# The order of a row set and a tile's difference in VectorE's steps of the dense pass

**Trace summary.** How to read it: one execution, slowest core, us unless ns; L and a number is a source line. 1 busy time by engine, 2 the same in 40 slices (tenths; PEclk the granted TensorE clock), 3 DMA queues, 4 the chain that set the end, 5 groups by cost and what they waited for, 6 DMA issues and landing times.

```text
span 3578.2 us, 56358 instructions
## 1 busy us (share of the span) xinstructions
PE 3309.2 (92%) x24502; PEld 2875.3 (80%) x24502; DVE 2863.5 (80%) x3396; ACT 1037.7 (29%) x1127; POOL 968.7 (27%) x516
## 2 busy tenths in 40 slices
PE   8999999899889997787999898999999999999997
PEld 6889987788668886643888887888888888888886
DVE  3875544499899769966699767888998999999996
ACT  2552223111023001100000433334434444444443
POOL 0000000012421332223122002344454545455450
PEclk9999999999999999898999999999999999999998
DMA  3442225588889997689788568899999999999995
GB/s 136 142 142 88 88 77 200 203 333 314 301 327 335 397 415 260 228 318 385 291 311 335 213 244 332 313 384 381 387 394 370 378 392 393 390 387 397 394 394 215
DMA packets 177271, 1071.92 MB, mean 300 GB/s; under 512 B 16257, under 2 KB 49153, under 8 KB 49409
## 3 DMA queue, kind: packets, MB, share of 16 engines
q0 software_dynamic: 73728, 536.90, 38.6%
q1 hardware_dynamic: 100992, 514.64, 37.7%
q10 hardware_dynamic: 2304, 16.78, 1.1%
HBM read 1047.29 MB, written 20.97 MB: 299 GB/s over the span
## 4 chain that ended last, share of the span: by engine, by line
PE 49%; DVE 33%; DMA 9%; issue 6%; ACT 3%; POOL 1%; DVEq 0%; SPq 0%; ACTq 0%
PE bank L699 11%; DVE gath L1374 7%; DVE acc L1380 6%; PE bank L735 4%; PE bank L997 4%; PE bank L999 4%; PE bank L998 4%; DMA gath<-in_peer_u,pick_i 3%; PE bank L960 3%; PE bank L695 2%; PE bank L969 2%; PE bank L971 2%; PE bank L970 2%; PE bank L696 2%; PE bank L697 2%
## 5 line engine op out<-in xcount | busy, mean ns | idle before, releaser
L1903 POOL DMA_INDIRECT gath<-in_peer_v,pick_i x256 | 639.5, 2498 | 902.7 <-DVE acc L1380 795.3
L699 PE MATMUL bank<-hT,ring 128*128 128x256 f32 (+1 forms) x3680 | 809.6, 380 | 6.2 <-ACT hT L1102 3.0
L699 PEld LDWEIGHTS bank<-hT,ring 128*128 128x128 f32 x3680 | 694.4, 190 | 111.0 <-ACT hT L1102 3.2
L1903 POOL DMA_INDIRECT gath<-in_peer_u,pick_i x256 | 329.0, 1285 | 1629.4 <-DVE dots L1374 886.4
L1374 DVE CUSTOM_DVE_ANT_0 gath<-gath,h 128x2048 f32<-128x2048 f32 x256 | 583.9, 2291 | 92.5 <-DMA gath<-in_peer_u,pick_i 87.0
L1380 DVE SCALAR_TENSOR_TENSOR acc<-gath,gates,acc 128x2048 f32<-128x2048 f32 x256 | 600.3, 2345 | 7.2 <-DMA gath<-in_peer_v,pick_i 4.4
L969 PE MATMUL bank<-h_r,S_r 128*128 128x256 f32 x1664 | 472.5, 284 | 31.2 <-DVE ring_r L1815 9.2
L970 PE MATMUL bank<-hT_r,S_r 128*128 128x256 f32 x1664 | 469.6, 282 | 0.0
L997 PE MATMUL bank<-S_r,yT_r 128*128 128x512 f32 x1024 | 406.1, 397 | 43.4 <-DVE S_r L1830 15.8
L999 PE MATMUL bank<-S_r 128*128 128x512 f32 x1024 | 403.1, 394 | 0.0
L1815 DVE TENSOR_TENSOR ring_r<-ring,S_r 128x2048 fp32r<-128x2048 f32 x142 | 324.2, 2283 | 47.4 <-ACT S_r L1314 47.4
(11 more groups left out here) (313 smaller groups left out, 5355.8 us busy)
## 6 DMA issues: line engine op xcount, KB each, us to landing
ring<-in_w_in SPq DMA_DIRECT2D x96, 1024.0 KB, 5.0
ring<-in_peer_uT SPq DMA_DIRECT2D x84, 1024.0 KB, 9.6
ring<-in_peer_v SPq DMA_DIRECT2D x78, 1024.0 KB, 8.1
ring<-in_wq SPq DMA_DIRECT2D x64, 1024.0 KB, 6.4
ring<-in_w_out SPq DMA_DIRECT2D x32, 1024.0 KB, 6.1
ws<-in_peer_v SPq DMA_DIRECT2D x24, 1024.0 KB, 8.0
ws<-in_peer_uT SPq DMA_DIRECT2D x22, 1024.0 KB, 10.7
S<-in_peer_v SPq DMA_DIRECT2D x22, 1024.0 KB, 8.0
```

The lines of the kernel that those rows point to most:

```text
L699: mm = pe.matmul(banks[i % 4][:, 0:n], ring[:, slot, k * P:(k + 1) * P], rhs(k), start=(k == 0), stop=(k == KT - 1))
L1903: pool.indirect_dma_start(gath[:, slot, :], None, A[("peer_u", "peer_v")[table]], bass.IndirectOffsetOnAxis(ap=pick_i[:, b, k:k + 1], axis ...
```

**Old kernel.**

| | before |
|---|---|
| time, median of three | 3570.17 us |
| the profiled execution's own time | 3580.05 us |
| its span | 3578.2 us |
| PE busy | 3309.2 us (92%) |
| DVE busy | 2863.5 us (80%) |
| ACT busy | 1037.7 us (29%) |
| POOL busy | 968.7 us (27%) |
| HBM, read and written | 299 GB/s over the span |

**Reference program.**

```python
act = jax.nn.gelu(jnp.einsum('pd,pkd->pk', xt, u)) * gt    # u = the 128 picked rows of u_tab
out = jnp.einsum('pk,pkd->pd', act, vv)                    # vv = the same rows of v_tab
x   = x + peer_ffn(h2, ...)
```

**Patch.** In VectorE's loop over the tiles, the row sets due in a step are divided: the first (or the only one) now stands ahead of the difference for the tile two ahead, after `sum_up`; the second one, in steps that have two, stays where both stood, behind the gelu, the gates and `x2_split_lo`. Nothing is added or left out, and no other engine's list is changed.

```diff
                 if (kind, j) == ("V", GROUP - 1):
                     sum_up(g)
+                due = rows_in_segment(t // GROUP, j, GROUP)
+                rows(due - due // 2)
                 if t + SPLIT_AHEAD < len(TILES):
                     tile_split_lo(t + SPLIT_AHEAD)
                 if kind == "U" and j % 2:
...
                 if X_SPLIT <= t < X_SPLIT + 4:
                     x2_split_lo(t - X_SPLIT)
-                rows(rows_in_segment(t // GROUP, j, GROUP))
+                rows(due // 2)
                 if (kind, g, j) in ACT_SPLIT_AT:
                     act_split_lo(ACT_SPLIT_AT.index((kind, g, j)))
```

**Forecast.** Three close limits: in 800 us TensorE busy 772.20, VectorE 740.94, transfers at 0.98. Terms of 5 to 7, about 2 and about 1 us gave 8 to 10 off 3570, about 3561; predicted 3562 us, range 3547 to 3575.

**Effect.** Change in run time: -0.33%.

| | before | after |
|---|---|---|
| time, median of 12 runs each | 3574.16 us | 3567.44 us |
| ratio of the times, 95% interval | | 0.9967 [0.9954, 0.9981] |
| the profiled execution's own time | 3580.05 us | 3564.78 us |
| its span | 3578.2 us | 3562.9 us |
| PE busy | 3309.2 us (92%) | 3306.3 us (93%) |

The kernel became 0.33% faster (0.19% to 0.46%), which is 11.8 us of 3574. No engine's busy time moved by more than 3 us except GpSimd's.

A forecast was written before the change was run, and what follows sets the result against it.

The forecast's parts named there:

- the place that was named for most of the gain: After a V group, where TensorE's next tile needs `sum_up`, which stood behind a row set: 5 to 7 us.
- `sum_up` and `act_split_lo` come one row set earlier in VectorE's list, and the difference loses no place in the alternation: In VectorE's list: both come 2.35 us earlier, while row sets and differences go on alternating.
- `sum_up` comes sooner, so TensorE starts up to 2.35 us sooner: After a V group: with `sum_up` ahead of the row set, TensorE's next tile starts up to 2.35 us sooner.
- VectorE's 14.4 us of idle time before the pair's first gelu should go: After `sum_up`: VectorE has one set more to do before that gelu, so 14.4 us idle in 11 places should go.
- The transfers are nearly full, so I count a third to a half, 5 to 7 us: After V groups: only a third to a half of the 14.4 us idle time counted, 5 to 7 us.
- About 2 us at the entry to V0, about 1 at V15: Between gates and `act_split_lo`: one set moves away, saving about 2 us at V0 and 1 at V15, perhaps partly hidden.
- The way to be slower: Earlier row sets delay tile loads or differences: 1 us lost per some 14 group pairs, about 3584 us; slower chance 0.14.

**Why the prediction was right.**

The change was forecast to bring 8 us, to 3562 us, faster with a chance of 0.52; it brought 11.8 us (of the two medians of 12 runs; ratio 0.9967, interval 0.9954 to 0.9981), with a median of 3567.44 us where the kernel before had 3574.16 beside it. Direction and size held, and so did the place that was named for most of the gain. How the change works on VectorE's list was told wrong in one step, and the measure taken for the size was a poor one.

**The main cause.** After each V group of eight tiles VectorE adds two PSUM banks into the residual (`sum_up`, line 1856), and TensorE's next U tile needs them. Before, VectorE did a row set of 2.35 us between the last difference of a tile ahead of `sum_up` and `sum_up` itself; now that row set is done ahead of the difference. VectorE often has to wait for ScalarE's high part before a difference anyway (78.2 us in all, in 37 places), and work put ahead of such a wait delays nothing. From the start of that difference to `sum_up` it was mostly 4.47 us and is 2.21. Three kernels show that this place matters. The kernel before with `sum_up` alone moved ahead of the row set took 3566.97 us against 3577.53, ratio 0.9971 (0.9959 to 0.9984), 10.4 us. The kernel after with `sum_up` put behind the next row set took 3573.34 us, about 3.6 us less than before (ratio 0.9990, 0.9975 to 1.0005), and TensorE waited 10.9 us for it in 8 places. The kernel before with `sum_up` moved behind a difference and the step's row sets took 3659.15 us, 80 us more, and TensorE waited 79.1 us for it in 13 places. In the first of the three `sum_up` has one row set fewer ahead of it in the list than in the kernels before and after, and in the second one more, so they show the cause and its direction but do not divide the 11.8 us exactly.

**"`sum_up` and `act_split_lo` come one row set earlier in VectorE's list, and the difference loses no place in the alternation": this step did not hold as put.** The change moves the row set of a step from behind the difference to ahead of it, and both places lie behind `sum_up` and ahead of `act_split_lo`. So each of these two has the same row sets and differences ahead of it as before, and it is the differences, the gelus and the gates that have one row set more ahead. `sum_up` comes sooner only in time, against the tiles that TensorE works on, and only where VectorE's list is held up by a wait in front of the difference. What was concluded from the step, 2.35 us sooner, was met all the same: 2.3 us in most places.

**"`sum_up` comes sooner, so TensorE starts up to 2.35 us sooner": right.** TensorE's wait for line 1856 fell from 5.8 us in five places (8.5 in seven by its weight loads) to 0.5 in one (0.9 in one). "Up to" matters: where TensorE is still in its V tile, as at 2844 us, it starts no sooner.

**"VectorE's 14.4 us of idle time before the pair's first gelu should go": this step did not hold as put.** It fell to 11.0 us in the profiled execution of the kernel after (6.6 with only `sum_up` moved). I had taken it for the measure of the gain; the nearer one was TensorE's own wait, together with how close to a wait its other starts were.

**"The transfers are nearly full, so I count a third to a half, 5 to 7 us": the size is not refuted, its reason is not borne out.** With `sum_up` alone moved the gain was 10.4 us, with an interval of 5.7 to 14.7 us that still takes in most of the forecast term; in the two profiled executions 7.1 us arose between the entries to V0 and V15. No run shows that the transfers take back a half or more. The DMA share stood at 0.98 and is 0.99 now, and the bytes went from 388 to 393 GB/s in the same window of 800 us; 1% of the 1240 us from 2240 to 3480 us is already 12 us. One thing was left out of the sum, TensorE's granted clock, and it is small. It fell to 0.57 for four microseconds behind the 3.17 us wait of the kernel before and stayed full behind the 0.52 us wait of the kernel after, but such stretches turn up in other places. Added up over 2240 to 3480 us in windows of 4 us, the missing clock comes to 15.4 us before and 13.6 us after, so about 2 us.

**"About 2 us at the entry to V0, about 1 at V15": the places were right, the total is not resolved.** At V0 TensorE's idle time fell from 8.40 to 6.92 us, 1.5 of the 2.35, since `act_split_lo` then waits 0.70 us for ScalarE. At V15 2.45 us went between the gates and the first product. With these two row sets moved alone the kernel took 3573.65 against 3577.53 us, ratio 0.9994 (0.9982 to 1.0005).

**The way to be slower, row sets asked for a step sooner pushing tile loads back or standing in front of the difference that TensorE needs, shows in small waits and not in the time.** VectorE's wait for fetched rows went from 4.4 us in 10 places to 5.1 in 11. TensorE's waits for differences rose from 35.7 to 38.0 us by its multiplications, and from 36.1 to 43.7 by its weight loads, most of it at V tiles (`ws_r` on line 997, from 4.4 to 9.4). Against that stand 5.3 us less for `sum_up` and 5.7 less for `act_split_lo`. Single late tiles occur in both kernels (ScalarE waited 14.24 us for one at 2752 us before, 13.18 us for one at 3390 us after), and they may be why the two profiled spans differ by more than the medians.

**What to carry to other kernels.**

In an engine that runs its list in order, look for short instructions that another engine needs, and at what long instruction stands between them and the wait that last held the list up: here 0.68 us of addition stood behind a row set of 2.35 us that could be done ahead of that wait. Swapping a regular pair of instructions does nothing to that pair, as they alternate anyway; what it changes is which of the two the rarer work follows. Write the list out before and after and count, since "comes sooner" in time need not mean "stands sooner" in the list. A near tie (the next engine starts within a microsecond of the release, wait or no wait) is a sign as good as a wait, and moving the suspect later shows how tight it is: here that cost 2.2%, where the gain to be had was 0.3%.

**What the runs showed of the hardware.**

A wait in front of a U tile can cost TensorE more than its length. In the kernel with the late `sum_up`, the granted clock was 0.72 and 0.63 (0.5 is 1.2 GHz, 1.0 is 2.4 GHz) in the windows around one of its restarts, and full again from 2908 us on. The columns of the first fence are the window and its length, the busy us of TensorE, its weight loads, VectorE, ScalarE and GpSimd, then the granted clock, the DMA share and GB/s; the second fence is TensorE in order of time:

```profile
2897.00:2904.00 7.00, 0.74 (x4) 0.28 (x2) 6.59 (x5) 3.73 (x2) 1.26 (x2) 0.72 1.02 422
2904.00:2908.00 4.00, 3.94 (x22) 3.94 (x23) 4.00 (x4) 0.00 (x0) 0.61 (x1) 0.63 1.00 418
2908.00:2912.00 4.00, 4.00 (x36) 4.00 (x35) 1.06 (x1) 0.63 (x1) 0.94 (x1) 1.00 1.02 403
```

```profile
2904.06 0.58 PE L969 MATMUL bank<-h_r,S_r 128*128 128x256 f32 x1 [6.32 <-DVE S L1856]
2904.44 0.42 PE L970 MATMUL bank<-hT_r,S_r 128*128 128x256 f32 x1
2904.66 0.41 PE L971 MATMUL bank<-h_r,ring_r 128*128 128x256 f32 x1
...
2907.22 0.28 PE L969 MATMUL bank<-h_r,S_r 128*128 128x256 f32 x1
2907.33 0.28 PE L970 MATMUL bank<-hT_r,S_r 128*128 128x256 f32 x1
```

After 6.32 us without work the products begin every 0.21 us, and from about 2907 us every 0.12. Over 1240 us of the groups (2240 to 3480 us) the mean granted clock is 0.96 in this kernel and 0.99 in the kernel before; added up in windows of 4 us, the missing clock is 55.3 us against 15.4, an estimate of 40 us of TensorE's time, beside the 79.1 us of waiting. The two make more than the 80 us that the kernel lost, so part of them took the place of other idle or slow time.

A wait of 3.17 us did the same in the kernel before, though later: its first products after the restart at 2671.26 us run at full clock, and only then the granted clock falls, to 0.57 in the mean of four microseconds.

```profile
2671.00:2672.00 1.00, 0.74 (x6) 0.74 (x7) 1.00 (x3) 0.41 (x1) 0.70 (x2) 1.00 0.98 410
2672.00:2676.00 4.00, 4.00 (x24) 4.00 (x23) 4.00 (x2) 1.50 (x1) 0.66 (x1) 0.57 1.01 422
```

In the kernel after, behind the wait of 0.52 us in the same place, it stays full:

```profile
2663.00:2667.00 4.00, 3.56 (x30) 3.57 (x31) 4.00 (x4) 0.95 (x2) 1.43 (x2) 1.00 1.02 426
2667.00:2671.00 4.00, 4.00 (x37) 4.00 (x36) 4.00 (x3) 1.13 (x1) 2.28 (x2) 1.00 1.02 422
```

In such four microseconds TensorE did 24 multiplications before and 37 after. So a wait taken from in front of a U tile can give back more than itself in its place. Over the whole of the groups little of this is left in the kernel after, 13.6 us of missing clock against 15.4, as the clock also falls in other places (to 0.58 in the four microseconds from 3340 us, for one). The Trainium skill, "TensorE: Matmul & The Clock Gate", section "What's actually happening", says that the array's clock is at 1.2 GHz when it has been idle and at 2.4 when busy, depending on how busy it has been recently; the rows above agree, with 0.63 behind the long wait and 1.00 four microseconds later.
